# A block of two layers with 32 experts: experts taken by their counts, every second one with 64 places

## The chip, the core and the metric

The kernel runs on one core of a Trainium2 chip. The metric is device microseconds of one execution, the median of three runs. TensorE multiplies, VectorE and ScalarE do the elementwise work, GpSimd issues the indirect transfers, and the SyncE queue (SP) issues the plain ones.

## What is computed

The input is 512 tokens of 1024 features in float32. A first block norms them, mixes them (a chunked mLSTM beside a pooling over windows), and sends each token to 4 of 32 experts. A second block (attention, a spatial gate, a last projection) follows. The change concerns the experts:

```
logits = (xt @ w_router + b_router)
top_vals, top_idx = lax.top_k(logits, 4)         # 4 experts a token, 32 experts
top_gates = jax.nn.softmax(top_vals, axis=-1)
...
gate = minimum(xb @ w_gate[e] + b_gate[e], 7)    # 1024 x 1024 each
up   = clip(xb @ w_up[e] + b_up[e], -7, 7)
y    = (gate * sigmoid(1.702 * gate) * (up + 1)) @ w_down[e] + b_down[e]
out[token] += top_gate * y
```

512 tokens with 4 choices give 2048 rows, 64 to an expert in the mean. The reference with its inputs gives counts from 45 to 109; expert 0 has 80, and of the other experts the sixteen with the fewest rows have 45 to 61.

## The kernel before

**Precision.** Every product of float32 numbers is made of three matmuls in a reduced format: both sides are split into a high part (rounded) and a low part (what is left), and high x high, high x low and low x high are added in PSUM. ScalarE writes the high part of the weights, `WH` (`high`, L937), VectorE subtracts it for the low part, `WL` (`low`, L1251).

**Pieces.** An expert has three weight matrices of 4 MB. Each comes as 4 pieces of 1 MB (256 rows of 1024), so 12 pieces an expert. SP loads a piece into one of 5 ring slots (`load`, L412) as soon as VectorE is done with the slot's last piece. WH and WL have 5 buffers each; `high` waits for TensorE to be done with the piece five before. In program order ScalarE and VectorE stand four pieces ahead of TensorE (`ahead`).

**An expert.** VectorE finds which token rows belong to it: a one-hot of places from the positions `P1` (L1505), a small matmul with the token numbers (`tensor_index`), three operations on the result (L1510 to L1514). GpSimd gathers the rows (`xg`, L1839). TensorE turns them (8 transposes, L692), ScalarE keeps them rounded (`xh`, L1078), VectorE keeps the rest (`xl`, L1518). The first 8 pieces give gate (PSUM banks 0, 1) and up (banks 2, 3), with biases added by four matmuls with one of eight columns (`sel8`). ScalarE applies limit and sigmoid to `eg` (L1087, L1089), VectorE the limit to `eu` and the product (L1524, L1529). The result is turned again (`hh`, `hl`), the down pieces follow in banks 4, 5, ScalarE copies to `ys` (L1095), GpSimd scatters it to `yd` (L1844).

**Order.** All engine programs are written out by hand. TensorE takes gate and up of expert e, then the transposes of e+1, then down of e-1, then the transposes of e's product. Every expert has 128 places, whatever its count, and experts come in the order 0 to 31. If a count passes 128, a loop at the end handles the rest (`further_...`).

**Start.** The counts are known after the last logits: VectorE makes `M16` (who chose whom), TensorE sums positions, VectorE makes `P1`, `cnt`, `DV16`. The biases lie split into three bf16 parts in DRAM (`b3d`), loaded to `b3` in advance.

Of the kernel before, what the change touches and what calls it, by code (L numbers as in the profile page):

```python
# [17 lines left out]
NS = 3  # L18
# [5 lines left out]
IDENT, LTRI, TRII, ONES, CAUS, SEL4, RCP, TOKK, IOTA, IOT1, OVJ, EPS5, EPS6, LIM, LIMS = 0, 128, 256, 384, 512, 640, 1152, 1216, 1232, 1264, 1392, 1395, 1396, 1397, 1398  # L24
NCST = 1400
NV = 15


def constants():
# [33 lines left out]
def program(nc, x, norm1_g, w_in, ig_b, fg_b, conv_w, head_norm_g, pool_w, pool_scale, w_out, norm2_g,  # L63
# [18 lines left out]
    C = place("C", [128, NCST], F32)  # L82
# [43 lines left out]
    b3d = nc.dram_tensor("b3d", [2, 4, 24, D], BF16).ap()  # L126
# [74 lines left out]
    iv = reg("iv", [128, 4], F32, 43)  # L201
    WH += [reg(f"WH{3 + i}", [128, 4, 512], F32R, 53.5 + 16 * i) for i in range(2)]
# [170 lines left out]
    s_eg, s_es, s_eu, s_eh, s_ys = sem("gate_kept"), sem("gate_sigmoid"), sem("up_kept"), sem("glu_ready"), sem("expert_out")  # L373
    s_sp, s_spt, s_spk = sem("weights_spread"), sem("weights_turned"), sem("weights_kept")
# [16 lines left out]
    NI = 3  # L391
    turn_banks = [(4, 7), (5, 6), (4, 7), (5, 6)]
# [14 lines left out]
    def load(n):  # L407
# [4 lines left out]
        S.dma_start(o.rearrange("p a f -> p (a f)") if first <= n < second else o, pieces[n]).then_inc(s_ring[spot[n]], 16)  # L412

    def sync_first():
# [7 lines left out]
        S.dma_start(C[:, IDENT + 128:NCST], cst[:, IDENT + 128:NCST]).then_inc(s_c, 16)  # L422
        S.dma_start(X[:, 3], xv[:, 3]).then_inc(s_x[3], 16)
        for n in range(n_v + 2, second + NS):
            load(n)
# [257 lines left out]
    def tensor_index(q, bank):  # L683
        P.wait_ge(s_oh, q + 1)
        for j in range(4):
            last = mm(PS[:, bank, 0:1], oh[q % NI][:, j], DV16[:, j, q:q + 1], j == 0, j == 3)
        last.then_inc(s_im, 1)

    def tensor_turn8(src):
        pairs_ = src.rearrange("t (c p k) -> t c k p", p=128, k=2)  # L690
        for k in range(8):
            last = P.transpose(PS[:, 6 + k // 4, 128 * (k % 4):128 * (k % 4) + 128], pairs_[:, k // 2, k % 2], ident)  # L692
        last.then_inc(s_tt, 1)

    def tensor_turn_rows(e):
# [8 lines left out]
        tensor_turn8(xg[e % 2])  # L704

    def tensor_turn_mid(e):
        P.wait_ge(s_eh, e + 1)
        P.wait_ge(s_tl, t_mid[e])
        tensor_turn8(eu.rearrange("p h f -> p (h f)"))

    def rows_by_columns(n, kc, b0, hi, lo, turned=0):

        wh, wl = by_rows(WH[buf[n]]), by_rows(WL[buf[n]])
        P.wait_ge(s_lo, n + 1)
        for k in range(2):
# [12 lines left out]
    def tensor_gate_up(e):  # L728
        P.wait_ge(s_th, t_rows[e] + 1)
        for p in range(8):  # L730
# [7 lines left out]
            last = rows_by_columns(n_g[e] + p, kc, 2 * which, xh, xl, 0 if p else t_rows[e] + 1)  # L738
            if p == 3:

                if e:
                    P.wait_ge(s_eu, e)
                else:
                    P.wait_ge(s_bh, 160)
                    P.wait_ge(s_cnt, 1)
                for n in range(4):
                    rows = slice(32 * n, 32 * n + 24)
                    last = mm(PS[:, n, :], sel8[rows, e % 8:e % 8 + 1].broadcast_to([24, 128]), b3[rows, e // 8], n >= 2, n < 2)
            last.then_inc(s_mm, 1)
            if p == 1 and e == 1:  # L750
# [13 lines left out]
    def tensor_down(e):  # L764
# [5 lines left out]
        for p in range(4):  # L770
            rows_by_columns(n_d[e] + p, p, 4, hh, hl, 0 if p else t_mid[e] + 1).then_inc(s_mm, 1)

    def tensor_experts():
        P.wait_ge(s_tall, 16)
        tensor_index(0, 7)
        tensor_turn_rows(0)
        for e in range(E + 1):
# [298 lines left out]
    def scalar_turn8(t, o):  # L1076
        A.wait_ge(s_tt, t + 1)
        A.activation(o, PS[:, 6:8, :].rearrange("p h (k t) -> p (h k) t", k=4), ACT.Copy).then_inc(s_th, 1)  # L1078

    def scalar_gate(e):  # L1080

        A.wait_ge(s_mm, done[n_g[e] + 4])
# [4 lines left out]
        A.activation(eg, PS[:, 0:2, :], ACT.Relu, scale=-1.0, bias=C[:, LIM:LIM + 1]).then_inc(s_eg, 1)  # L1087
        A.wait_ge(s_eg, e + 1)
        A.activation(eg, eg, ACT.Gelu_apprx_sigmoid, scale=-1.0, bias=C[:, LIM:LIM + 1]).then_inc(s_es, 1)  # L1089

    def scalar_out(e):
        if e >= 2:
            A.wait_ge(s_y[e % 2], 16 * (e // 2))
        A.wait_ge(s_mm, done[n_d[e] + 4])
        A.activation(ys[e % 2], PS[:, 4:6, :], ACT.Copy).then_inc(s_ys, 1)  # L1095

    def scalar_experts():
        A.wait_ge(s_h2, 64)
        high(first + NX - 1)
        scalar_turn8(0, xh)  # L1100
        for e in range(E + 1):
            if e < E:
                for p in range(8):
                    high(ahead(n_g[e] + p))
                    if p == 0 and e >= 2:
                        scalar_out(e - 2)
                    if p == 1 and e:
                        scalar_turn8(t_mid[e - 1], hh)
                    if p == 4:
# [4 lines left out]
            else:  # L1114
                scalar_out(E - 2)
                scalar_turn8(t_mid[E - 1], hh)
            for p in range(4):
                if e:
                    high(ahead(n_d[e - 1] + p))
                if p == 1 and e + 1 < E:  # L1120
                    scalar_turn8(t_rows[e + 1], xh)
# [313 lines left out]
    def vector_routing():  # L1435
# [53 lines left out]
        vector_index(0, 7)  # L1489

    def vector_further_count():
        V.wait_ge(s_cnt, 1)
        for j in range(3):
            last = V.tensor_scalar(ovm[:, :, j], cnt, 128.0 * (j + 1), None, ALU.is_gt)
# [594 lines left out]
```

## Time and profile before

| | us |
|---|---|
| median of 3 runs | 1820.58 (1819.94 to 1821.59) |
| the profiled execution | 1819.26 |
| its span | 1817.9 |
| TensorE busy | 1771.9 (97%) |
| VectorE busy | 1394.6 (77%) |
| ScalarE busy | 1174.6 (65%) |
| GpSimd busy | 201.6 (11%) |
| mean DMA rate | 268 GB/s, 487.96 MB |

The experts run from about 235 to 1375 us. Busy times are averages over stages with different limits. A matmul's duration in the profile overlaps with the next one's, so the spacing of starts is what counts, and a TensorE that is 100% busy need not be at its peak. The rows of the trace stand in a section of their own below.

### The profile page before, as it was taken

To read this page: it belongs to the slowest core of one execution; us is meant where nothing else is said; L and a number is where in the kernel's file an instruction comes from. 1 tells how busy PE (TensorE), PEld (TensorE's weight loads), DVE (VectorE), ACT (ScalarE), POOL (GpSimd) and SP (SyncE) were. 2 spreads that over 40 slices of the span, in tenths; PEclk is the share of its full clock that TensorE was granted. 3 is DMA by queue.
4 is the path that set the end of the run, shared out by engine and by line. 5 is a ranking of instruction groups with operands and counts; after the bars stand their busy time and mean duration, and the time that the engine had idled before them with its cause. 6 is when DMAs were issued, how large, how long until landed. Compare 5 with 4: busy or idle time off the path is not lost.

```text
span 1817.9 us, 20788 instructions
## 1 busy us (share of the span) xinstructions
PE 1771.9 (97%) x8267; PEld 1425.1 (78%) x8267; DVE 1394.6 (77%) x1204; ACT 1174.6 (65%) x883; POOL 201.6 (11%) x139
## 2 busy tenths in 40 slices
PE   7999889999999999999999999999998999999998
PEld 5777768888888888888888888888884777778887
DVE  4577679999899999989998998999895524775343
ACT  4354558777777777787777777777773346665232
POOL 1412011112111111211111121111001000000000
PEclk9999989999999999999999999999998999999999
DMA  7412369999999999999999999999995322122221
GB/s 271 125 47 82 131 250 376 369 364 365 386 373 358 380 372 366 368 372 372 366 370 370 373 362 376 368 371 368 374 367 230 128 81 70 47 75 93 93 81 47
DMA packets 96291, 487.96 MB, mean 268 GB/s; under 512 B 14376, under 2 KB 16080, under 8 KB 46272
## 3 DMA queue, kind: packets, MB, share of 16 engines
q1 hardware_dynamic: 81696, 462.64, 67.3%
q0 software_dynamic: 10288, 18.19, 2.7%
q10 hardware_dynamic: 4208, 5.77, 1.0%
q8 instruction: 67, 1.10, 0.2%
q14 instruction: 32, 0.26, 0.0%
HBM read 481.95 MB, written 21.36 MB: 277 GB/s over the span
## 4 chain that ended last, share of the span: by engine, by line
PE 94%; DVE 3%; ACT 2%; issue 1%; DMA 1%; ACTq 0%; SPq 0%; DVEq 0%; POOLq 0%
PE PS L455 87%; PE PS L692 3%; PE PS L872 1%; PE PS L884 1%; DVE WL L1251 0%; PE PS L567 0%; PE PS L865 0%; DMA ring<-in_w_in_dram 0%; PE PS L487 0%; DVE X L1590 0%; DVE Pp L1680 0%; DMA xg<-h2d,tok 0%; ACT Pp L1183 0%; ACT L1181 0%; ACT PH L1186 0%
## 5 line engine op out<-in xcount | busy, mean ns | idle before, releaser
L1251 DVE TENSOR_TENSOR WL<-ring,WH 128x2048 fp32r<-128x2048 f32 x428 | 970.2, 2287 | 246.3 <-ACT WH L937 240.4
L937 ACT ACTIVATE WH<-ring 128x2048 fp32r<-128x2048 f32 x428 | 818.7, 1916 | 350.8 <-PE PS L455 344.9
L455 PE MATMUL PS<-WH,xh 128*128 128x512 f32 x1024 | 326.5, 400 | 2.2 <-ACT xh L1078 2.2
L455 PE MATMUL PS<-WL,xh 128*128 128x512 f32 x1024 | 318.4, 392 | 0.0
L455 PE MATMUL PS<-WH,xl 128*128 128x512 f32 x1024 | 275.6, 391 | 0.0
L455 PEld LDWEIGHTS PS<-WH,xl 128*128 128x128 f32 x1024 | 192.8, 188 | 41.8
L455 PEld LDWEIGHTS PS<-WL,xh 128*128 128x128 f32 x1024 | 192.7, 188 | 41.7
L455 PEld LDWEIGHTS PS<-WH,xh 128*128 128x128 f32 x1024 | 185.7, 189 | 44.1 <-issue 7.2
L1844 POOL DMA_INDIRECT yd<-ys,dst x32 | 68.2, 2131 | 961.7 <-ACT ys L1095 961.7
L455 PE MATMUL PS<-WH,hh 128*128 128x512 f32 x512 | 160.5, 395 | 1.1 <-ACT hh L1078 1.1
L455 PE MATMUL PS<-WL,hh 128*128 128x512 f32 x512 | 158.4, 391 | 0.0
L455 PE MATMUL PS<-WH,hl 128*128 128x512 f32 x512 | 137.5, 390 | 0.0
L455 PE MATMUL PS<-h,WH 128*128 128x512 f32 x288 | 113.4, 394 | 0.0
L455 PEld LDWEIGHTS PS<-WH,hl 128*128 128x128 f32 x512 | 96.1, 188 | 20.6
L455 PE MATMUL PS<-l,WH 128*128 128x512 f32 x288 | 112.2, 390 | 0.0
L455 PE MATMUL PS<-h,WL 128*128 128x512 f32 x288 | 112.1, 389 | 0.0
L455 PEld LDWEIGHTS PS<-WL,hh 128*128 128x128 f32 x512 | 96.1, 188 | 20.2
L455 PEld LDWEIGHTS PS<-WH,hh 128*128 128x128 f32 x512 | 94.1, 189 | 19.4 <-ACT hh L1078 1.3
L1839 POOL DMA_INDIRECT xg<-h2d,tok x32 | 82.8, 2588 | 42.3 <-DVE tok L1514 21.3
L455 PEld LDWEIGHTS PS<-h,WH 128*128 128x128 f32 x288 | 54.1, 188 | 11.8 <-issue 0.2
L455 PEld LDWEIGHTS PS<-h,WL 128*128 128x128 f32 x288 | 54.1, 188 | 11.3
L455 PEld LDWEIGHTS PS<-l,WH 128*128 128x128 f32 x288 | 54.1, 188 | 10.8
(349 smaller groups left out, 2059.3 us busy)
## 6 DMA issues: line engine op xcount, KB each, us to landing
ring<-in_w_gate_dram SPq DMA_DIRECT2D x128, 1024.0 KB, 7.2
ring<-in_w_up_dram SPq DMA_DIRECT2D x128, 1024.0 KB, 7.0
ring<-in_w_down_dram SPq DMA_DIRECT2D x128, 1024.0 KB, 7.9
ring<-in_w_in_dram SPq DMA_DIRECT2D x32, 1024.0 KB, 5.6
ring<-in_w_out_dram SPq DMA_DIRECT2D x8, 1024.0 KB, 5.2
yk<-yd SPq DMA_DIRECT2D x4, 1024.0 KB, 8.4
X<-in_x_dram SPq DMA_DIRECT2D x4, 512.0 KB, 9.6
h2d<-HV ACTq DMA_DIRECT2D x4, 512.0 KB, 2.9
```

The source lines that it names most:

```text
L455: return P.matmul(ps, a, b, start=start, stop=stop)
L692: last = P.transpose(PS[:, 6 + k // 4, 128 * (k % 4):128 * (k % 4) + 128], pairs_[:, k // 2, k % 2], ident)
L872: last = P.matmul(flat[:, OFF[i] + 128 * (i2 - i):OFF[i] + 512 - 128 * i], tri[:, 0 if i2 == i else 1], part[:, OFF[i2]:OFF[i2] + 512 - 12 ...
L884: last = P.matmul(flat[:, OFF[i]:OFF[i] + 512 - 128 * i], kT[r0:r0 + 64, ch, 128 * i:128 * i + 128], nq[r0:r0 + 64, ch, 128 * i:512], star ...
L937: A.activation(WH[buf[n]], ring[spot[n]], ACT.Copy).then_inc(s_hi, 1)
L1251: V.tensor_tensor(WL[buf[n]], ring[spot[n]], WH[buf[n]].bitcast(F32), SUB).then_inc(s_lo, 1)
L1839: G.indirect_dma_start(xg[i], None, h2d, bass.IndirectOffsetOnAxis(tok[:, e:e + 1], 0), bounds_check=T - 1, oob_is_err=False).then_inc(s_x ...
L1844: G.indirect_dma_start(yd, bass.IndirectOffsetOnAxis(dst[:, e:e + 1], 0), ys[e % 2].rearrange("p h f -> p (h f)"), None, bounds_check=T * ...
```

## The change

- A sort on VectorE (`vector_order`) ranks the experts by count, expert 0 forced to be first. Place 2h gets rank h, place 2h+1 rank 16+h: even places have the 16 with the most rows, odd ones the 16 with the fewest. Selections, positions and counts are made again for that order.
- Expert at an odd place (`small`): 64 places. Its turned rows stand as high | low side by side in one tile of 128 columns, so WH meets both in one matmul (128 columns), WL the high ones alone (64 columns): 8 matmuls a piece. What the low rows gave lies in PSUM partitions 64 to 127; ScalarE copies it (`egl`, `eul`, `ysl`), and a matmul pair with a shifted identity (`foldw`) adds it to partitions 0 to 63 (`tensor_fold`). Three folds an expert.
- SP reads the expert's number from SBUF and computes addresses of pieces from it.
- The biases are gathered by row number in the new order (four indirect transfers), and a second table `selz` of columns has zeros on the right half.
- The loop for the rest takes over 128 at even places, over 64 at odd ones.

The core of the diff:

```diff
+    small = lambda e: e % 2 == 1
+    places = lambda e: HALF if small(e) else 128
...
+    def rows_of(w, ex, kc):
+        return w[0, bass.ds(ex, 1), 256 * kc:256 * kc + 256].rearrange("a (p k) f -> p (a k f)", k=2)
+    def sync_experts():
+        for p in range(8):
+            load(n_g[0] + p)
+        S.wait_ge(s_sig, 1)
...
+                ex = S.value_load(sigi[0:1, e:e + 1], min_val=0, max_val=E - 1)
+                for p in range(8):
+                    load(n_g[e] + p, rows_of((w_gate, w_up)[p // 4], ex, p % 4))
...
+        if stacked:
+            if turned:
+                P.wait_ge(s_tl, turned)
+            for w in (wl, wh) if kc else (wh, wl):
+                n = 128 if w is wh else HALF
+                for k in range(2):
+                    kk = 2 * kc + k
+                    for hf in range(2):
+                        last = mm(PS[0:n, b0 + hf, :], hi[:, kk, 0:n], w[:, k, 512 * hf:512 * hf + 512], kk == 0 and w is wh and b0 != 2,
+                                  kk == 7 and w is wh and b0 != 0)
+            return last
...
+    def tensor_fold(b0, lows):
+        for hf in range(2):
+            last = P.matmul(PS[0:HALF, b0 + hf, :], foldw[HALF:128], lows[HALF:128, hf], start=False, stop=True, skip_group_check=True)
...
+            if small(e) and p == 1 and e >= 3:
+                P.wait_ge(s_low, fold["out", e - 2])
+                tensor_fold(4, ysl).then_inc(s_fold, 1)
+            if small(e) and p == 6:
+                P.wait_ge(s_low, fold["gate", e])
+                tensor_fold(0, egl).then_inc(s_fold, 1)
...
+            if p == 0 and small(e + 1):
+                P.wait_ge(s_low, fold["up", e + 1])
+                tensor_fold(2, eul).then_inc(s_fold, 1)
...
+    def scalar_gate_low(e):
+        A.wait_ge(s_mm, done[n_g[e] + 4])
+        A.wait_ge(s_eh, e)
+        A.activation(egl[HALF:128], PS[HALF:128, 0:2, :], ACT.Copy).then_inc(s_low, 1)
...
-                    if p == 4:
+                    if p == (6 if small(e) else 4):
                         scalar_gate(e)
...
+    def vector_order():
+        V.scalar_tensor_tensor(key, cnt, 32.0, late[:, KEYB:KEYB + E], MUL, ADD).then_inc(dv.sem, dv.one())
+        for i in range(4):
+            V.wait_ge(dv.sem, dv.n)
+            V.max(srt[:, 8 * i:8 * i + 8], key).then_inc(dv.sem, dv.one())
...
+        G.indirect_dma_start(b3[:, g], None, b3d.rearrange("w i e (h f) -> (w i e h) f", h=2), bass.IndirectOffsetOnAxis(bidx[:, g:g + 1], 0),
```

How instructions move, at three places. First TensorE, the down pieces of an expert (`hh`, `hl` the turned product, `WH`, `WL` the weights). Before:

```order
L455 MATMUL PS<-WH_56,hh 128x512 [waits weights_low]
L455 MATMUL PS<-WH_56,hh 128x512
L455 MATMUL PS<-WL_59,hh 128x512 x2
L455 MATMUL PS<-WH_56,hh 128x512 x2
L455 MATMUL PS<-WL_59,hh 128x512 x2
L455 MATMUL PS<-WH_56,hl 128x512 x4
```

Now, the last down piece of an expert with 64 places, the transposes of the next, and the first gate pieces of the following small expert with the fold of `ysl`:

```order
L516 MATMUL PS<-WL_59,hh 64x512 [waits weights_low]
L516 MATMUL PS<-WL_59,hh 64x512 x3
L516 MATMUL PS<-WH_56,hh 128x512 x4
L755 MATMUL PS<-C,eu 128x128 [waits expert_turned_low,glu_ready]
L755 MATMUL PS<-C,eu 128x128 x7
L516 MATMUL PS<-WH_57,xh 128x512 [waits weights_low,expert_turned_low,gate_kept,expert_turned_high]
L516 MATMUL PS<-WH_57,xh 128x512 x3
L516 MATMUL PS<-WL_60,xh 64x512 x4
L516 MATMUL PS<-WL_177,xh 64x512 [waits weights_low]
L516 MATMUL PS<-WL_177,xh 64x512 x3
L516 MATMUL PS<-WH_175,xh 128x512 x4
L769 MATMUL PS<-ysl,foldw 64x512 [waits lows_kept]
```

Twelve matmuls of a piece became eight, and a fold that waits for ScalarE came in behind the second piece.

Second ScalarE, from the copy of `hh` to the copy for `up` (the `WH` rows are high parts, one a piece). Before:

```order
L937 ACTIVATE WH_57<-ring_52 128x2048 [waits matmul_groups,ring_1_landed]
L1095 ACTIVATE ys_153<-PS 128x1024 [waits matmul_groups,rows_0_scattered]
L937 ACTIVATE WH_159<-ring_53 128x2048 [waits matmul_groups,ring_2_landed]
L1078 ACTIVATE hh<-PS 128x1024 [waits expert_turned]
L937 ACTIVATE WH_160<-ring_54 128x2048 [waits matmul_groups,ring_3_landed]
L937 ACTIVATE WH_58<-ring_55 128x2048 [waits matmul_groups,ring_4_landed]
L937 ACTIVATE WH_56<-ring_51 128x2048 [waits matmul_groups,ring_0_landed]
L1087 ACTIVATE eg<-PS,C 128x1024 [waits glu_ready,matmul_groups]
```

Now, in an expert with 64 places:

```order
L1186 ACTIVATE hh<-PS 128x1024 [waits expert_turned]
L1042 ACTIVATE WH_57<-ring_52 128x2048 [waits matmul_groups,ring_1_landed]
L1223 ACTIVATE ys_154<-PS 64x1024 [waits lows_folded,rows_1_scattered]
L1042 ACTIVATE WH_175<-ring_53 128x2048 [waits matmul_groups,ring_2_landed]
L1191 ACTIVATE egl<-PS 64x1024 [waits glu_ready,matmul_groups]
L1042 ACTIVATE WH_176<-ring_54 128x2048 [waits matmul_groups,ring_3_landed]
L1042 ACTIVATE WH_58<-ring_55 128x2048 [waits matmul_groups,ring_4_landed]
L1042 ACTIVATE WH_56<-ring_51 128x2048 [waits matmul_groups,ring_0_landed]
L1211 ACTIVATE eg<-PS,C 64x1024 [waits glu_ready,lows_folded]
L1213 ACTIVATE eg<-eg,C 64x1024 [waits gate_kept]
L1042 ACTIVATE WH_57<-ring_52 128x2048 [waits matmul_groups,ring_1_landed]
L1195 ACTIVATE eul<-PS 64x1024 [waits matmul_groups]
```

The copies of low halves stand between the high parts, and `eg` and `ys` each stand two pieces later than before.

Third VectorE at the start, behind the index of expert 0 (`iv`, `dst`, `tok`). Before, the next low part follows `tok` at once:

```order
L1514 TENSOR_SCALAR tok<-dst 128x1 [waits vector_step]
L1251 TENSOR_TENSOR WL_60<-ring_52,WH_57 128x2048 [waits weights_high,rows_0_gathered]
L1518 TENSOR_TENSOR xl<-PS,xh 128x1024 [waits expert_turned_high]
L1505 TENSOR_SCALAR oh_156<-iot_73,P_71 128x128 x4
L1505 TENSOR_SCALAR oh_157<-iot_73,P_71 128x128 x4
```

Now the sort stands there (its last rows; nine more come ahead of them):

```order
L1639 TENSOR_SCALAR ki<-ki 128x32 [waits vector_step]
L1641 TENSOR_SCALAR sigf<-ki 128x2x16 [waits vector_step]
L1643 CAST sigi<-sigf 128x32 [waits vector_step]
L1644 TENSOR_TENSOR eqr<-sigf,mf 128x512
L1646 TENSOR_TENSOR t_171<-sigf,sel_64 128x32
L1649 TENSOR_REDUCE M_133<-eqr 128x128 [waits vector_step]
L1650 TENSOR_REDUCE bf<-t_171 128x4
L1651 TENSOR_TENSOR e2r<-eqr,C 128x512
L1654 TENSOR_SCALAR bidx<-bf,late 128x4 [waits vector_step]
L1656 TENSOR_REDUCE DV_72<-e2r 128x128
L1386 TENSOR_TENSOR WL_60<-ring_52,WH_57 128x2048 [waits weights_high,rows_0_gathered]
L1698 TENSOR_TENSOR xl<-PS,xh 128x1024 [waits expert_turned_high]
```

Behind `xl` the positions and counts are made a second time, ahead of the one-hots.

## Rows read from the trace of the kernel before

**Rows 1.** Page, busy tenths in 40 slices of the span.

```profile
PE   7999889999999999999999999999998999999998
DMA  7412369999999999999999999999995322122221
```

**Rows 2.** Windows: busy of PE, PEld, DVE, ACT, POOL; clock, DMA share, GB/s.

```profile
400.00:500.00 100.00, 100.00 (x474) 81.54 (x473) 91.37 (x67) 78.24 (x49) 14.75 (x6) 1.00 0.97 371
```

**Rows 3.** Chain of waits, 600 to 900: start, us, engine, count.

```profile
690.36 22.66 PE PS L455 x104
725.86 22.66 PE PS L455 x104
```

**Rows 4.** Waits, 400 to 1300, then SP's: us, times, longest.

```profile
ACT WH L937 <- PE PS L455: 197.2, 202, 1.8
```
```profile
SPq L410 <- DVE WL L1251: 1512.2, 419, 33.3
```

**Rows 5.** Timeline of TensorE: starts of two gate pieces.

```profile
802.19 0.62 PE L455 MATMUL PS<-WH,xh 128*128 128x512 f32 x2
...
804.91 0.62 PE L455 MATMUL PS<-WH,xh 128*128 128x512 f32 x2
```

**Rows 6.** Groups by form, 400 to 1300: busy us, mean ns.

```profile
L1251 DVE TENSOR_TENSOR WL<-ring,WH 128x2048 fp32r<-128x2048 f32 x305 | 691.1, 2287 | 76.7 <-ACT WH L937 76.2
L937 ACT ACTIVATE WH<-ring 128x2048 fp32r<-128x2048 f32 x305 | 584.4, 1917 | 199.2 <-PE PS L455 197.2 <-DMA ring<-in_w_down_dram 1.4
L1839 POOL DMA_INDIRECT xg<-h2d,tok x25 | 68.0, 2720 | 7.6 <-issue 7.6
L1095 ACT ACTIVATE ys<-PS 128x1024 f32<-128x1024 f32 x26 | 26.2, 1007 | 0.0
```

**Rows 7.** DMA view, 400 to 1300, then 60 to 180: median us to landing.

```profile
DMA packets 51070, 333.08 MB, mean 370 GB/s; under 512 B 8830, under 2 KB 8830, under 8 KB 12069
ring<-in_w_gate_dram SPq DMA_DIRECT2D x100, 1024.0 KB, 7.2
```
```profile
ring<-in_w_gate_dram SPq DMA_DIRECT2D x4, 1024.0 KB, 5.2
```

**Rows 8.** Windows inside experts: last columns clock, DMA share, GB/s.

```profile
418.00:439.00 21.00, 21.00 (x100) 17.29 (x100) 18.67 (x13) 16.74 (x11) 0.00 (x0) 1.00 1.00 392
439.00:451.00 12.00, 12.00 (x59) 10.04 (x58) 11.27 (x7) 9.50 (x7) 4.92 (x2) 1.00 0.91 317
451.00:475.00 24.00, 24.00 (x115) 19.36 (x114) 21.67 (x19) 18.60 (x12) 0.00 (x0) 1.00 1.00 404
```

**Rows 9.** Timeline of VectorE and of ScalarE, 470 to 512.

```profile
472.62 1.22 DVE L1518 TENSOR_TENSOR xl<-PS,xh 128x1024 fp32r<-128x1024 f32 x1
473.76 1.21 DVE L1529 SCALAR_TENSOR_TENSOR eu<-eu,eg 128x1024 f32<-128x1024 f32 x1
```
```profile
476.63 1.92 ACT L937 ACTIVATE WH<-ring 128x2048 fp32r<-128x2048 f32 x1 [0.81 <-PE PS L455]
```

**Rows 10.** Timeline of VectorE at the start of the experts.

```profile
223.35 0.68 DVE L1477 TENSOR_TENSOR e<-eq,C 128x512 f32<-128x512 f32 x1
...
226.45 0.16 DVE L1512 SCALAR_TENSOR_TENSOR dst<-PS,iv 128x1 int32<-128x1 f32 x1
226.64 0.15 DVE L1514 TENSOR_SCALAR tok<-dst 128x1 int32<-128x1 int32 x1
...
231.99 2.29 DVE L1251 TENSOR_TENSOR WL<-ring,WH 128x2048 fp32r<-128x2048 f32 x1 [5.20 <-DMA xg<-h2d,tok]
```

**Rows 11.** Chain of waits, 1330 to 1395: the last down pieces.

```profile
1364.23 11.19 PE PS L455 x48
```

**Rows 12.** Windows outside the experts: busy, clock, DMA share, GB/s.

```profile
225.00:230.00 5.00, 0.25 (x4) 0.19 (x4) 1.26 (x8) 1.86 (x2) 1.13 (x1) 0.50 0.07 10
...
1394.00:1401.00 7.00, 6.99 (x17) 3.04 (x16) 2.56 (x3) 2.59 (x5) 1.04 (x1) 0.98 1.02 426
...
1408.00:1415.00 7.00, 4.97 (x14) 2.55 (x13) 6.01 (x9) 2.97 (x7) 0.00 (x0) 0.76 0.09 9
...
1499.00:1506.00 7.00, 5.28 (x30) 4.56 (x30) 4.89 (x6) 3.87 (x4) 0.00 (x0) 1.00 0.05 5
```

More of the change, by code:

```diff
@@ L391, in program @@
     NI = 3
+    small = lambda e: e % 2 == 1
+    places = lambda e: HALF if small(e) else 128
+    fold = {}
+    for e in range(1, E + 2, 2):
+        for what, e_ in (("out", e - 2), ("gate", e), ("up", e)):
+            if 0 < e_ < E:
+                fold[what, e_] = len(fold) + 1
     turn_banks = [(4, 7), (5, 6), (4, 7), (5, 6)]
@@ L404, in spread_out, with load @@
         return V.tensor_reduce(o, e2, AX, ADD)
-    def load(n):
+    def load(n, piece=None):
         if prior[n] >= 0:
@@ L411, in load @@
         o = ring[spot[n]]
-        S.dma_start(o.rearrange("p a f -> p (a f)") if first <= n < second else o, pieces[n]).then_inc(s_ring[spot[n]], 16)
+        S.dma_start(o.rearrange("p a f -> p (a f)") if first <= n < second else o,
+                    pieces[n] if piece is None else piece).then_inc(s_ring[spot[n]], 16)
+    def rows_of(w, ex, kc):
[4 more added lines that the diff above has]
+        S.wait_ge(s_sig, 1)
+        ex = 0
+        for e in range(1, E + 1):
+            last_ex = ex
+            if e < E:
+                ex = S.value_load(sigi[0:1, e:e + 1], min_val=0, max_val=E - 1)
+                for p in range(8):
+                    load(n_g[e] + p, rows_of((w_gate, w_up)[p // 4], ex, p % 4))
+            for p in range(4):
+                load(n_d[e - 1] + p, rows_of(w_down, last_ex, p) if e > 1 else None)
     def sync_first():
@@ L421, in sync_first @@
         S.dma_start(X[:, 2], xv[:, 2]).then_inc(s_x[2], 16)
-        S.dma_start(C[:, IDENT + 128:NCST], cst[:, IDENT + 128:NCST]).then_inc(s_c, 16)
+        S.dma_start(C[:, IDENT + 128:NC1], cst[:, IDENT + 128:NC1]).then_inc(s_c, 16)
         S.dma_start(X[:, 3], xv[:, 3]).then_inc(s_x[3], 16)
-        for n in range(n_v + 2, second + NS):
+        for n in range(n_v + 2, first):
+            load(n)
+        sync_experts()
+        for n in range(second, second + NS):
             load(n)
@@ L737, in tensor_gate_up @@
                     P.wait_ge(s_eg, e)
-            last = rows_by_columns(n_g[e] + p, kc, 2 * which, xh, xl, 0 if p else t_rows[e] + 1)
+            last = rows_by_columns(n_g[e] + p, kc, 2 * which, xh, xl, 0 if p else t_rows[e] + 1, small(e))
             if p == 3:
@@ L1115, in scalar_experts @@
                 scalar_out(E - 2)
-                scalar_turn8(t_mid[E - 1], hh)
+                scalar_turn8(t_mid[E - 1], hh, E - 1)
             for p in range(4):
+                if p == 0 and small(e):
+                    scalar_up_low(e)
                 if e:
```

242 lines of the change are left out of this document (186 added, 56 removed).

## The prediction

> **What bounds the kernel now.** I read the page's slices first. From about a tenth to three quarters of the span every slice has TensorE at 9 tenths and the DMA engines at 9 [rows 1]; two resources are near their ends at once, so a gain on one may be met by the other. Next the windows: in the middle of the stage TensorE is busy 100 of 100 us at full clock, VectorE 91, ScalarE 78, and the DMA engines' share is 0.97 at 371 GB/s [rows 2]. The chain of waits then says who is last: it runs through TensorE alone, and its pieces repeat every 35.50 us [rows 3]. One expert is 35.5 us, 32 of them 1136 us of the 1817.9. The waits agree: ScalarE's copies wait for TensorE 197 us in 900 [rows 4], 202 times, while no landing stands among the long waits. TensorE sets the pace; transfers are late nowhere.
>
> What it does in 35.5 us: 12 pieces of weights, each 12 matmuls, from 802.19 to 804.91 in 2.72 us, so 0.227 apart [rows 5]; 12 x 2.72 is 32.6, and the two turns of 8 transposes each, the four bias matmuls and the index make the remaining 2.9.
>
> **How far the others are from their ends.** VectorE: 0.915 of 35.5 is 32.5 us an expert, 12 x 2.29 of it low parts [rows 2, 6]. ScalarE: 0.78 of 35.5 is 27.7. DMA: 333.08 MB in 900 us [rows 7] is 13.14 MB an expert. How fast could it come? Within each expert the rate has two levels: 21 to 24 us at some 400 GB/s with the share at 1.00, then 12 us at 317 with the share at 0.91 [rows 8]. Four high stretches in a row lie between 392 and 404, and their mean is 398. At 398 GB/s an expert takes 33.0 us. The low stretches begin where VectorE has operations of 1.2 us beside the low parts, two in a row from 472.62 and one shortly before [rows 9], so that the five ring slots come free late. That the queue is mostly full shows in the landing, too: 7.2 us in this stretch against 5.2 us for the same megabyte where the ring is quiet [rows 7].
>
> Here the Trainium skill speaks against the change. *DMA: Bandwidth & Descriptors*, section Specifications, gives a core's HBM limit as about 358 GB/s; by that the 370 of now is already the end, and the change is worth nothing. The trace has 404 over 24 us, so as a limit it is passed. A later section of the page (on iDMA beside SDMA) has a load stream alone at 408.7 GB/s; by that an expert would take 32.2 us.
>
> **The change part by part.**
>
> TensorE, an expert with 64 places. A piece goes from 12 matmuls to 8: high weights meet high and low rows in one product of 128 columns, low weights the high rows in one of 64. All still stream 512 columns, so I take 0.227 each: 48 fewer are -10.9 us. The transposes have 64 columns: still 16, with half to stream, so between nothing and half of what two turns take (8 transposes are about 0.9, from the 2.9 above less bias and index): I take -0.9. Three folds of 2 matmuls: +1.4. So 35.5 - 10.4 = 25.1, and a pair of experts 60.6 instead of 71.0. If TensorE stayed the bound, this were -16 x 10.4 = -166 us. It can't: DMA needs 2 x 33.0 = 66.0 a pair.
>
> VectorE: two low turned parts go from 1024 to 512 elements (1.22 to about 0.68, the row of a 128x512 operation [rows 9, 10]), -1.1, and the one-hots about -0.2: 31.1 for such an expert, mean 31.8. ScalarE: the two turned copies go from 1.0 to 0.6, -0.8; three copies of low halves come, at the 1.0 of the `ys` copy [rows 6], +3.0: 29.9, mean 28.8. Neither passes 33.0, but VectorE then has 96% to do of a stage at 33.0, and the stretches where it lags are those in which the DMA starves.
>
> So what holds a pair? In the run of 12 pieces with 64 places TensorE has slack, needing about 25 of 33 us, and the DMA sets the pace. In the next 12 pieces, with 128 places, TensorE still needs the old 35.5, less the turns that are now half: 35.2. TensorE may lag by up to 5 pieces of WH, and it enters this run some 4 behind, since the glu of the expert comes on VectorE only after the low part of piece 13 and TensorE's turn waits for it. There is room for one piece, not for several. Bounds of a pair: 66.0 if the buffers smooth all and the dips go; 71.0 if each stall of VectorE and the new hand-overs eat the rest. The nearest rows are 33.0 for the small one and 35.2 for the large one: 68.2, or 34.1 an expert. 32 x (35.5 - 34.1) = -45 us.
>
> The new waits. Three times for such an expert TensorE waits for a low copy of ScalarE, which stands behind a high copy: at most 1.92 + 1.0 + the landing for which that copy waits. In the run with slack this costs nothing (8 us of slack, three waits of about 2). The exception is the fold of `up`, which stands after the first large piece; what queues behind it is three large pieces, the turn of the glu and the next expert's first piece, and ScalarE waits for those only from 5 pieces on. I cost it at 0 to 1 us a pair, inside the bounds above. ScalarE's gate copy moves from after piece 4 to after piece 6; its reader (the glu) comes 7 pieces later.
>
> SP: one register load per expert and a few register instructions ahead of each load of a piece. The trace has no such load on SP. SP waits 1512 us in all for VectorE [rows 4], 419 times, 3.6 us each: below nothing the cost can't be, and a slot that lies free 0.3 us longer would at worst cost a tenth of a transfer, 0.3 us a piece. With two other transfers in flight it costs nothing, and I take 0.
>
> Start. The sort of the counts and the new selections stand on VectorE after the index of expert 0, before the third low part: 19 operations. Twelve small ones in a chain at 0.20 (226.45 to 226.64) are 2.4; four with 512 elements at 0.68, 2.7; three small, 0.5: 5.6 us. VectorE idles 5.20 us there, until the rows of expert 0 land [rows 10]. Cost 0.5, plus 0.5 for positions and counts anew, two operations between 0.2 and 0.7 that come in a stretch where TensorE is slow. TensorE's second set of 14 position matmuls lies in the wait for `xh`. The bias gathers on GpSimd, 2.7 us each as its row gathers [rows 6], push the gather of expert 2's rows some 8 us, needed 20 us later: 0. If the chain ran twice as long, +6.
>
> End. The last expert is small: its 4 pieces, 11.19 us now [rows 11], have 32 matmuls for 48, -3.6; a low copy and a fold before the last `ys`, 1.0 + 0.6 + 0.1, come in: -1.9.
>
> Sum: -45 + 1 - 2 = -46. The profiled execution took 1819.26 us (its span 1817.9 and 1.4 around it), 1.3 below the median of 1820.58; 1819.3 - 46 = 1773.
>
> **The rivals.**
>
> A, the DMA is the only limit: dips vanish with TensorE's pace gone from the ring. Pair 66.0: 32 x 2.5 = -80, so 1738. For it: reads of `yk` run at 426 GB/s [rows 12]. Against: VectorE at 96%.
>
> B, most is lost in coupling: the DMA share of 0.965 is taken as work and not rate, so an expert can't pass 0.965 x 35.5 = 34.3, and hand-overs take another 0.4 (two waits of ScalarE on TensorE of 0.8 [rows 9]): 34.7, -26 us, 1793.
>
> C, no gain: the 370 GB/s of the stage is a ceiling for long stretches, high levels being paid by low ones. Then 13.14 MB take 35.5, and only start and end are left: 1818. For it: the levels alternate without exception. Against: the low ones come with a share of 0.91, so the engines idled. (The Trainium skill's figure in *DMA: Bandwidth & Descriptors*, Specifications, would be such an end.)
>
> D, slower: TensorE's granted clock. It is 0.50 where TensorE did next to nothing (225 to 230, busy 0.25 of 5), and at half rate a piece takes twice its 2.72; at 1408 to 1415, busy 4.97 of 7, it is 0.76, while at 1499 to 1506, busy 5.28 of 7, it stays 1.00 [rows 12]. These are the 1.2 and 2.4 GHz levels. In the small run it would be busy 25 of 33, as in the last of these, but in gaps of under 1 us. If the small run fell to half, its 25 us became 50, and a pair 50 + 37 = 87: +256 us. It is slower than before as soon as over a third of the small run goes at half clock (25 x 4/3 + 37 is 70).
>
> E, the change doesn't do what it says: if one of the 16 smaller experts had over 64 rows, the loop at the end would run. From the reference with its inputs the largest of them has 61. Under 1 in 100.
>
> **How the numbers follow.** Forecast 0.48; A, and faster still, 0.18; B 0.22; C 0.05; D and other losses 0.07. Two runs of this kernel can tell apart 0.2%, 3.6 us. Faster: 0.48 + 0.18 + 0.22 and a little of C, 0.89; same 0.04; slower 0.07. The range reaches from A to between B and C: 1735 to 1806.
>
> **What would show it.** TensorE's mean busy time in the stage falls from 100 to about 90 of 100, its matmuls on rows of 64 places are 8 a piece, 0.23 apart, at clock 1.00. GB/s in the stage rises from 370 to about 385, share to 0.98 or more; VectorE to 93 to 95 of 100. The chain of waits leaves TensorE for landings and VectorE's low parts in the small runs. ScalarE's wait for TensorE shrinks from 197 us to under 100, and waits for landings appear. It is wrong if the rate doesn't pass 370, if the clock falls, or if TensorE's waits on the folds reach 5 us an expert.

## The result, and the profile after

The changed kernel takes 1804.92 us (median of 4 runs, 1799.80 to 1807.08) where the kernel before takes 1821.09 on the same chip (4 runs, 1819.94 to 1822.52). The ratio is 0.991, 95% interval 0.988 to 0.993: 16 us faster, where 46 were forecast. The direction was right, the size of the main term was not; the time lies at the slow edge of the stated range of 1735 to 1806.

The slices of the page, beside [rows 1]:

```profile
PE   7999879999999998998989998999988999999998
DVE  4567689899899989988989998999875524775343
DMA  7311369999999999999999999999985422122221
```

The middle of the stage in windows (busy of PE, PEld, DVE, ACT, POOL; granted clock, DMA share, GB/s), beside [rows 2, 7]:

```profile
400.00:500.00 100.00, 92.30 (x424) 65.37 (x422) 92.42 (x69) 86.18 (x57) 15.15 (x6) 1.00 0.99 386
400.00:700.00 300.00, 278.78 (x1264) 200.87 (x1262) 274.90 (x200) 247.07 (x160) 44.70 (x18) 0.99 0.98 377
700.00:1000.00 300.00, 277.18 (x1249) 202.19 (x1248) 270.24 (x197) 247.17 (x159) 41.47 (x16) 0.98 0.97 376
```

TensorE has room now (93 of 100 us; about 90 were forecast). Its clock has not quite stayed: the mean is 0.98, because of short stretches at 0.50 that are shown below. And the first 100 us flatter: over the long windows the rate is 377 GB/s, up from 370, not 385 or more, and no engine is at its end. VectorE is at 91%, ScalarE at 82%, the DMA engines at 0.97.

The chain of waits has left TensorE alone (94% of it before, 58% now). These are shares of the whole span. First the page's shares, then a part of the chain in order of time (start, us, what):

```profile
PE 58%; DVE 19%; DMA 8%; issue 8%; ACT 7%; SPq 0%; DVEq 0%; ACTq 0%; POOLq 0%
```
```profile
450.81 10.19 DMA ring<-in_w_gate_dram
...
461.02 1.93 ACT WH L1042
...
465.19 1.02 DVE eu L1708
...
466.32 2.28 DVE WL L1386
468.60 0.60 DVE xh L1696
469.20 1.13 DVE eu L1714
470.33 8.82 DVE WL L1386 x4
...
479.27 9.12 DMA ring<-in_w_down_dram
...
494.49 0.29 ACT eul L1195
...
506.77 23.05 PE PS L516 x104
...
575.46 24.66 PE PS L516 x104
```

The 104 matmuls in one piece, which [rows 3] show in every expert, stand only in the experts with 128 places now: 23 to 25 us of each 70. In the rest of a pair of experts the chain goes round the ring: VectorE's low part frees a slot, a transfer of 9 to 10 us fills it, ScalarE copies the high part, VectorE works off four low parts that had piled up behind its side operations, a slot comes free. In that part none of the links is a resource at its end; together they are a loop.

The two pieces of 104 matmuls differ by 1.6 us, and that is TensorE's clock. Windows inside the second:

```profile
577.00:580.00 3.00, 3.00 (x8) 2.33 (x8) 3.00 (x2) 0.01 (x1) 2.94 (x1) 0.50 0.63 205
580.00:583.00 3.00, 3.00 (x14) 2.46 (x14) 1.84 (x2) 2.54 (x3) 2.68 (x2) 1.00 0.96 284
```

Windows of 1 us from 400 to 1300 show eight such stretches at 0.50 (the lower of the two levels, 1.2 GHz), each about 3.4 us long and none in the same windows of the kernel before. The seven between 430 and 1270 all lie where TensorE works off 12 pieces for 128 places (the large runs below), and each begins less than 3 us behind the end of a wait of TensorE of 1.0 to 2.7 us: four behind a wait for `xl`, three behind one for the low copy `eul`.

The waits from 400 to 1300 (us, times, longest), beside [rows 4]:

```profile
ACT WH L1042 <- PE PS L516: 115.9, 129, 3.9
DVE WL L1386 <- ACT WH L1042: 80.7, 86, 1.8
ACT WH L1042 <- DMA ring<-in_w_down_dram: 27.3, 22, 2.6
PE PS L769 <- ACT eul L1195: 21.7, 13, 2.7
PE PS L516 <- DVE oh L1681: 15.8, 12, 1.3
PE PS L755 <- DVE eu L1714: 10.5, 13, 1.2
```

ScalarE's wait for TensorE fell from 197.2 to 115.9 us (under 100 was expected) and waits for landings appeared, as the prediction had it. TensorE now waits itself, 0.8 to 1.7 us at a time in the mean, for a low copy, for the one-hots and for the glu. These are small, but the low copy's wait falls in the run where it was to have no slack to lose.

TensorE in a small run, and the hand-overs after it (timeline):

```profile
460.44 1.17 PE L755 MATMUL PS<-C,xg 64*128 64x64 f32 x8
461.54 1.19 PE L516 MATMUL PS<-WH,hh 128*128 128x512 f32 x4
462.57 2.00 PE L516 MATMUL PS<-WL,hh 128*64 128x512 f32 x8
464.41 1.09 PE L516 MATMUL PS<-WH,hh 128*128 128x512 f32 x4
...
483.44 0.24 PE L516 MATMUL PS<-DV,oh 128*128 128x1 f16 x4 [1.31 <-DVE oh L1681]
...
490.28 1.20 PE L755 MATMUL PS<-C,xg 128*128 128x128 f32 x8 [0.28 <-issue]
491.23 0.70 PE L516 MATMUL PS<-WH,hh 128*128 128x512 f32 x2
...
495.56 0.68 PE L769 MATMUL PS<-eul,foldw 64*64 64x512 f32 x2 [1.32 <-ACT eul L1195]
...
505.64 1.14 PE L755 MATMUL PS<-C,eu 64*128 64x64 f32 x8 [0.97 <-DVE xl L1698]
```

A small piece takes 1.84 us (462.57 to 464.41), the 8 x 0.23 of the prediction. Eight transposes of 64 columns hold TensorE from 460.44 to 461.54, 1.10 us; eight of 128 columns hold it 0.95 (490.28 to 491.23): half the columns save nothing, they cost a little more.

From the starts of the turns of `xg` the two kinds of run can be measured apart. I call large the run from a turn with 128 places to the next (12 pieces for 128 places), small the other. Over 430 to 1270 the large run takes 40.65 us in the mean (11 of them, 39.5 to 42.4), the small 29.36 (12 of them, 27.4 to 30.2): 70.0 a pair, 35.0 an expert, 35.49 before. The prediction had 35.2 and 33.0. The large runs with a stretch at 0.50 take 41.1 in the mean (7), those without 39.9 (4). Over the whole stage the turn of expert 0 begins 1.2 us later than before (233.25 for 232.01) and that of expert 31 15.6 us earlier (1300.25 for 1315.86): 16.8 us over 31 experts, 0.54 each.

A small run and the large one behind it, as windows (columns as above):

```profile
460.44:490.28 29.84, 27.05 (x126) 17.60 (x125) 29.42 (x22) 25.18 (x17) 2.96 (x2) 1.00 0.98 372
490.28:529.76 39.48, 37.19 (x171) 29.11 (x171) 34.68 (x25) 32.40 (x22) 9.40 (x2) 1.00 0.96 386
```

TensorE is busy 27.05 us of the small run, where the prediction had 25.1, and 37.19 of the large one, where it had 35.2.

### The profile page after: what moved, and what is told of

It is laid out like the page before. It is cut to its first block, busy times and chain, and to the rows that moved or that the text cites. A ratio compares the mean times of both kernels' runs of the same rounds, so it can differ in the third digit from the quotient of the medians.

```text
span 1805.7 us, 20193 instructions
## 1 busy us (share of the span) xinstructions
PE 1684.4 (93%) x7609; PEld 1258.7 (70%) x7609; DVE 1380.5 (76%) x1226; ACT 1212.3 (67%) x931; POOL 229.4 (13%) x143
## 4 chain that ended last, share of the span: by engine, by line
PE 58%; DVE 19%; DMA 8%; issue 8%; ACT 7%; SPq 0%; DVEq 0%; ACTq 0%; POOLq 0%
PE PS L516 52%; DVE WL L1386 12%; DMA ring<-in_w_down_dram 7%; ACT WH L1042 4%; DVE eu L1708 2%; DVE eu L1714 2%; PE PS L977 1%; PE PS L755 1%; DMA ring<-in_w_gate_dram 1%; PE PS L989 1%; ACT eg L1211 1%; ACT eul L1195 1%; DVE xl L1698 1%; DVE xh L1696 1%; PE PS L628 0%
## 5 line engine op out<-in xcount | busy, mean ns | idle before, releaser
L516 PE MATMUL PS<-WH,xh 128*128 128x512 f32 x1024 | 309.1, 403 | 2.2 <-DVE xh L1696 1.5
L516 PE MATMUL PS<-WL,xh 128*64 128x512 f32 (+1 forms) x1024 | 300.9, 398 | 0.0
L516 PEld LDWEIGHTS PS<-WL,xh 128*64 128x64 f32 (+1 forms) x1024 | 164.0, 164 | 72.4 <-issue 9.0
L2039 POOL DMA_INDIRECT yd<-ys,dst x32 | 94.6, 2956 | 924.3 <-ACT ys L1223 924.3
L516 PE MATMUL PS<-WL,hh 128*64 128x512 f32 (+1 forms) x512 | 149.4, 399 | 0.0
L516 PE MATMUL PS<-WH,xl 128*128 128x512 f32 x512 | 140.4, 397 | 0.0
L516 PEld LDWEIGHTS PS<-WH,xl 128*128 128x128 f32 x512 | 98.8, 193 | 21.5
L516 PEld LDWEIGHTS PS<-WL,hh 128*64 128x64 f32 (+1 forms) x512 | 84.5, 165 | 33.3
L516 PE MATMUL PS<-WH,hl 128*128 128x512 f32 x256 | 71.1, 401 | 0.0
L755 PE MATMUL PS<-C,eu 128*128 128x128 f32 (+1 forms) x256 | 38.0, 290 | 22.2 <-DVE eu L1714 12.0
```

Of the source, the lines that this page charges most:

```text
L516: return P.matmul(ps, a, b, start=start, stop=stop)
L755: last = P.transpose(PS[:, 6 + at_ // 512, at_ % 512:at_ % 512 + n], pairs_[0:n, k // 2, k % 2], ident[0:n, 0:n])
L2039: G.indirect_dma_start(yd, bass.IndirectOffsetOnAxis(dst[0:n, e:e + 1], 0), ys[e % 2][0:n].rearrange("p h f -> p (h f)"), None, bounds_che ...
```

## The experiments

Each was run beside the kernel before on its chip (medians 1820.4 to 1820.9 there). Periods are read from the turns of `xg`, as above; each edit is to the changed kernel unless it says otherwise.

**e1, half the transfer.**

```diff
+        src = pieces[n] if piece is None else piece
+        if n_g[1] <= n < second:
+            S.dma_start(o.rearrange("p a f -> p (a f)")[:, 0:1024], src[:, 0:1024]).then_inc(s_ring[spot[n]], 16)
+            return
```

> The changed kernel with every piece of experts 1 to 31 loaded by half (4 KB of 8 KB a partition; the other half of the slot keeps old numbers). All instructions stay. Theory R (the transfers and their five slots hold the pace since TensorE has slack): one expert falls from 35.0 us to what the engines give, about 32, so near 1805 - 90 = 1715. Theory V (VectorE's side operations hold it) and theory H (TensorE's waits for the low copies and folds hold it): no change, 1795 to 1805.

Measured: 1762.22 us, ratio 0.968 (0.965 to 0.971). The period is 33.3 us (37.4 large, 29.3 small). Windows:

```profile
400.00:700.00 300.00, 288.46 (x1325) 209.05 (x1326) 286.25 (x208) 260.03 (x169) 48.74 (x18) 1.00 0.64 207
```

With the DMA engines at 0.64 an expert still takes 33.3 us: the engines by themselves, with their waits on each other, are no faster than the forecast's DMA limit of 33.0. VectorE is at 95%.

**e3, half of VectorE's low parts.**

```diff
+            m = 2 if n_g[1] <= n < second else 4
+            V.tensor_tensor(WL[buf[n]][:, 0:m], ring[spot[n]][:, 0:m], WH[buf[n]][:, 0:m].bitcast(F32), SUB).then_inc(s_lo, 1)
```

> The changed kernel with VectorE's low parts of the experts' pieces cut to half the columns (1.15 us for 2.29; TensorE multiplies old numbers in the other half). Theory V: an expert falls by several us, to DMA's 33 or below, 1740. Theory R: a slot comes free 1.1 us sooner of a loop of some 14 us, so the rate rises by a few per cent at most, 1770 to 1790. Theory H: within 5 us of 1805.

Measured: 1750.38 us, ratio 0.961 (0.959 to 0.964), period 33.0. Windows and DMA view:

```profile
400.00:700.00 300.00, 288.57 (x1321) 211.56 (x1320) 178.44 (x208) 259.93 (x169) 21.36 (x19) 0.99 1.00 395
700.00:1000.00 300.00, 292.64 (x1349) 216.17 (x1348) 178.27 (x210) 260.55 (x169) 20.94 (x18) 0.99 1.00 400
```
```profile
ring<-in_w_gate_dram SPq DMA_DIRECT2D x104, 1024.0 KB, 9.6
```

With VectorE at 59% the DMA share is 1.00 and the period is the 33.0 us that the prediction worked out from [rows 7, 8]: the 398 GB/s hold over long windows too (395 and 400 over 300 us each), and with five slots only this run, with VectorE's low parts cut, reached them.

**e5, both cuts.**

> The changed kernel with both cuts of e1 and e3: pieces loaded by half and low parts over half the columns. What is left is TensorE with its waits and ScalarE. Theory two-resources (the stream alone holds 33.0 us an expert, VectorE alone 33.3, and with both at that level and five slots between them they lose 2 us more): without either an expert goes to TensorE's own 31 to 32, 1700 to 1715. Theory H (TensorE's hand-overs are a floor of their own): it stays at 32.5 or above, 1730 to 1750.

Measured: 1731.25 us, ratio 0.950 (0.948 to 0.953), period 32.3. The chain in order of time:

```profile
465.45 10.04 PE PS L519 x48
475.49 0.61 PE PS L772 x2
...
481.84 1.02 ACT eul L1198
...
482.90 0.68 PE PS L772 x2
483.58 8.38 PE PS L519 x36
491.96 1.10 PE PS L758 x8
493.06 23.02 PE PS L519 x104
...
530.03 1.07 PE PS L519 x4
```

From 465.45 to 530.03 a pair takes 64.6 us of TensorE and its hand-overs, not 60.6. The two turns of 64 columns were to save 0.9 and cost 0.5 instead (1.10 each from start to start, where one of 128 columns takes 0.87), three folds take 1.8 rather than 1.4, and one wait for a low copy stays even here (1.1). The remaining 1.1 lies in small amounts over the pieces and the bias. The large run takes 38.1 here, the small one 26.5. So TensorE's own end, hand-overs included, is at 32.3 us and not at 30.3.

**e2, the gathers and scatters gone**, transfers of 1 KB in their place (`yd` is filled with constants ahead of the experts, by transfers on SP).

```diff
+        if e >= 3:
+            G.dma_start(xg[i][0:16, 0:16], h2d[0:16, 0:16]).then_inc(s_xg[i], 16)
+            return
...
+        if e < E - 2:
+            G.dma_start(yd[16 * e:16 * e + 16, 0:16], ys[e % 2][0:16, 0, 0:16]).then_inc(s_y[e % 2], 16)
+            return
```

> The changed kernel without the row transfers: from expert 3 on the gather moves 16 pieces of 64 B instead of rows, and the scatter likewise for all but the last two experts (yd is filled early with constants in a stretch with an idle DMA). Theory R, if the indirect transfers cost the weight stream more than their bytes (the low stretches of the rate lie on them): 12.58 MB at 400 GB/s are 31.5 us, bounded by the engines at about 33, so 1735 to 1750. Theory R by bytes alone (4% fewer): 33.7 an expert, about 1765. Theories V and H: within 5 us of 1805.

Measured: 1784.46 us, ratio 0.980 (0.977 to 0.983), period 34.0 for 35.0. In the changed kernel they are this queue (packets, MB, share of 16 engines; 400 to 1300):

```profile
q0 software_dynamic: 5680, 12.97, 3.9%
```

3.9% is 1.4 us of an expert, and the period gives back 1.0. That is no more than their bytes, so no stall of their own shows; and a part of it is the clock, which falls to 0.50 four times here instead of eight.

**e4, no low copies and no folds.** The three copies, the three folds and their waits are taken out; the readers take the unfolded sums.

> The changed kernel without the low copies on ScalarE and the folds on TensorE (the low halves' share of the small experts is left out of the sums). Theory H: the waits of TensorE of about 3 us a pair and the copies' 3 us go, an expert gains 1.5 to 2.5, 1740 to 1760. Theory R: ScalarE has 3 us less in a pair, so slots turn a little faster, 1795 to 1800. Theory V: no change.

Measured: 1806.75 us, ratio 0.993 (0.991 to 0.996), period 35.1: taking the folds out brings back nothing of the 30 us. Windows:

```profile
400.00:1300.00 900.00, 826.76 (x3675) 619.83 (x3674) 812.38 (x579) 691.55 (x436) 122.84 (x51) 0.95 0.97 374
```

ScalarE is freed of 50 us in 900 and the period doesn't move. TensorE's waits for `eul` (21.7 us) are gone, but those for `xl` grow from 9.2 to 37.2. The run doesn't show that the folds are free, though: the clock is 0.95 against 0.98, with 29 stretches at 0.50 for the eight of the changed kernel. Large runs with one such stretch take 40.1 us here and 41.1 there, so 1 us a pair may be hidden.

**e6, four slots in the ring; e12, the same in the kernel before.**

```diff
-    spot = [n % NR if n < second else (second + (n - second) % NS) % NR for n in range(NP)]
+    spot = [n % NR if n < first else (n - first) % 4 if n < second else (second + (n - second) % NS) % NR for n in range(NP)]
```

> The changed kernel with four ring slots for the experts in place of five. Theory two-resources with too few slots between: a slot's loop of 14 us loses one of five, an expert goes from 35.0 to 38 or more, above 1900. Theory V or H: the slots matter little, below 1825.

> The kernel before the change with four ring slots for the experts. TensorE holds its pace there at 35.5 us, the changed kernel with four slots took 37.5: if slots and not TensorE hold that, this kernel comes to 37 to 38.5 too, 1870 to 1915. If TensorE's even pace spares slots: below 1850.

Measured: 1889.85 us, ratio 1.037 (1.034 to 1.040), and 1855.35, ratio 1.019 (1.017 to 1.021), the one a little under what was expected, the other between its two cases. The periods are 37.5 and 36.5. One slot fewer costs the changed kernel 85 us and the kernel before 35; at four slots the change loses. Windows of the two, in that order:

```profile
400.00:1300.00 900.00, 805.32 (x3539) 585.27 (x3539) 770.03 (x557) 695.55 (x445) 105.31 (x48) 0.96 0.94 351
```
```profile
400.00:1300.00 900.00, 882.86 (x4144) 713.01 (x4143) 801.82 (x565) 681.75 (x420) 120.71 (x50) 1.00 0.95 360
```

The slot isn't all of the 85: TensorE spends 79 us at 0.50 here and 27 in the changed kernel, which can be worth up to 26 us. The kernel before keeps 1.00.

**e9, a sixth slot from expert 3 on; e13, the same in the kernel before.** The slot lies in two halves where space is free, so it takes two transfers, two copies and two subtractions a turn.

```diff
+    ring5 = [place("ring5a", [128, 2, 512], F32, B3), reg("ring5b", [128, 2, 512], F32, 48)]
...
+    spot = [n % NR if n < six else (5, *((six + i) % NR for i in range(NR)))[(n - six) % 6] if n < second else (second + (n - second) % NS) % NR for n in range(NP)]
```

> The changed kernel with a sixth ring slot from expert 3 on, in two halves of 4 KB a partition that lie free by then (two transfers, two copies and two subtractions for its pieces). Theory two-resources with too few slots between: a fourth slot more was worth 2.5 us an expert (four against five), a sixth should give back 0.5 to 1.2 of the 2 us between 35.0 and 33.0: 1770 to 1790. If five are enough and VectorE's order decides: within 5 us of 1805.

> The kernel before with the sixth ring slot from expert 3 on, as in the run of six slots of the changed kernel. If the slot only pays where the expert period is no longer set by TensorE, TensorE still holds 35.5 us an expert here and the time is 1816 to 1822 us. If the slot by itself gives what the changed kernel gained by it, about 1.35 us an expert over some 28 experts, it is 1780 to 1785 us, and the change in the order of the experts would be worth little beside it.

Measured: 1765.79 us (1764.26 to 1770.55), ratio 0.971 (0.969 to 0.973), period 33.4 (37.4 large, 29.5 small). The kernel before with it takes 1822.04, ratio 1.001 (1.000 to 1.002), period 35.5 as ever. Windows of the two, in that order:

```profile
400.00:1300.00 900.00, 861.15 (x3931) 626.38 (x3930) 853.55 (x654) 775.69 (x553) 150.08 (x52) 1.00 0.99 389
```
```profile
400.00:1300.00 900.00, 900.00 (x4258) 736.15 (x4257) 824.49 (x625) 704.76 (x483) 125.08 (x51) 1.00 0.97 370
```

And one large run of e9:

```profile
485.70:523.00 37.30, 37.04 (x170) 29.09 (x170) 34.46 (x27) 30.35 (x22) 8.64 (x2) 1.00 1.01 411
```

The slot takes 39 us off the changed kernel and nothing off the kernel before. With six slots the change is worth 56 us, with five 16, with four it costs 34. This version is faster than both kernels. TensorE is busy 37.04 of 37.30 us in its large run, so that run is at TensorE's own end. The clock falls to 0.50 once in 900 us here and eight times with five slots; at 1.1 to 1.6 us each, 8 to 11 of the 39 us come by that way.

**e7, the sort alone** (every expert keeps 128 places; order, addresses from registers and gathered biases stay).

```diff
-    small = lambda e: e % 2 == 1
+    small = lambda e: False
```

> The changed kernel with 128 places for every expert: the sort, the addresses from a register, and the gathered biases stay; the stacked halves, the low copies and the folds go. All theories: TensorE holds the pace at 35.5 us as before the change; the start costs 1 to 2 us. 1821 to 1824. If the addresses cost SP something that shows, above 1826.

Measured: 1819.22 us (8 runs), ratio 0.999 (0.998 to 1.001), period 35.49. **e11, piece addresses fixed in the program**, no register load on SyncE (so the weights are those of other experts than the rows ask for):

```diff
-                    load(n_g[e] + p, rows_of((w_gate, w_up)[p // 4], ex, p % 4))
+                    load(n_g[e] + p)
```

> The changed kernel with the pieces' addresses fixed in the program (weights of the expert by its old number, so not the one that its rows ask for); SP loads no register. Theory two-resources: a slot's loop gets shorter by what SP's instructions took, at most 0.3 us of 14: 1795 to 1803. If SP's part were large: below 1790. If it is nothing: 1803 to 1807.

Measured: 1804.67 us, ratio 0.992 (0.990 to 0.994), the changed kernel's own time. The order by itself changes nothing that can be measured, and the register loads, which the prediction put at nothing, cost nothing.

**e8, the one-hots on GpSimd, an expert ahead; e10, the same with six slots.**

```diff
+    def gpsimd_one_hot(q):
...
+        for j in range(4):
+            last = G.tensor_scalar(oh[q % NI][:, j, 0:n], iot16[:, 0:n], P1[:, j, q:q + 1], None, ALU.is_equal)
```

> The changed kernel with the one-hots of experts 3 to 31 on GpSimd instead of VectorE, an expert ahead. Takes 0.7 us an expert from VectorE and the wait of TensorE of 1.3 us for it in each small expert. Theory two-resources: -0.4 to -0.7 us an expert, 1783 to 1792. Theory R (transfers alone): no change. Should the engines get in each other's way in SBUF, slower: above 1810.

> Six slots and the one-hots on GpSimd together. With the slots no longer short VectorE's 0.7 us an expert should count: 3 to 10 us below the run with six slots alone. If VectorE isn't near its end: the same as that.

Measured: 1804.15 us, ratio 0.990 (0.988 to 0.993), and 1770.68, ratio 0.973 (0.971 to 0.975). The whole gains nothing: VectorE loses about 0.8 us of work an expert and TensorE a wait of 1.3 us in each small one, but with five slots the time stays, and with six the median is 5 us above e9. The group of e8, by line, and TensorE at the start of the experts:

```profile
L2041 POOL TENSOR_SCALAR oh<-iot,P 128x64 f16<-128x64 f16 (+1 forms) x92 | 126.8, 1390 | 1.0
```
```profile
257.36 0.26 PE L516 MATMUL PS<-DV,oh 128*64 128x1 f16 x4 [3.75 <-POOL oh L2041]
```

An operation of 0.23 to 0.29 us on VectorE takes 1.39 on GpSimd, beside a VectorE that is busy nine tenths of the time. The traces show where the gain goes. At the start TensorE waits 3.75 us for the one-hots, and the turn of expert 3 begins at 329.9 instead of 323.2 (in e10 at 329.4, in e9 at 322.1). From there to the turn of expert 31 it is 965.7 us in e8 and 977.0 in the changed kernel, 0.40 an expert, the lower end of what was expected (931.6 in e10, 936.6 in e9). So the move pays in the middle of the stage and loses it at the start.

## Why the prediction was wrong in its main term

**The step that failed** is "The nearest rows are 33.0 for the small one and 35.2 for the large one: 68.2, or 34.1 an expert", -45 us. Measured are 29.4 and 40.65, 70.0 a pair. Both terms are off, and in opposite directions.

The large run at 35.2 had TensorE's work too low. TensorE is busy 37.2 us in it, 37.0 in e9, and wherever large and small runs alternate, in the experiments too, no large run is shorter than 37.0. For the pair it is 64.2 us of work instead of 60.6, for the reasons given at e5. The stretches at 0.50, 1.6 us in 7 large runs of 11, make 1.0 a pair. The rest up to 70.0 is 4.8 us of waits; six slots leave 2.7 of them.

The small run at 33.0 was to go at the stream's pace. Twelve pieces in 29.4 us are 429 GB/s, more than the stream gives even in e3, and the windows of the two runs show that it carried 372 in the small one and 386 in the large one, nearly the same. So the small run lives partly on pieces already in the ring and the buffers behind it, and the large run has to bring them back. The pair is what counts, and its bound of 66.0 needed the ring to smooth 11 us between the two runs and TensorE to need no more than 60.6. Neither held.

**Three limits within 1 us, and a loop.** The prediction compared each resource with 33.0 by its busy time alone. The runs put the ends at 33.0 for the stream (e3), 33.3 for the engines without it (e1), 32.3 for TensorE with its hand-overs (e5). No single one explains 35.0. The ring does for the larger part: at 35.0 / 12 = 2.92 us a piece five slots give a slot 14.6 us to be filled, copied, subtracted and issued anew; transfer (7.1 to 8.6 in the median, 9 to 10 where the chain passes), 1.9 of ScalarE and 2.3 of VectorE are 11 to 14, and any queueing behind a side operation comes on top. With four, five and six slots the period is 37.5, 35.0 and 33.4, near its three limits only at the last. That a single cut of either party (e1, e3) brings 1.7 to 2.0 us, and both only 2.7, says the same. The smaller part is the clock: eight stretches at 0.50, at 1.1 to 1.6 us each, are 9 to 13 us of the 900, or 0.3 to 0.5 an expert. They are all but gone where the waits are short (one in e1 and one in e9) and more frequent where they are long (e4, e6), so they may follow from the loop; no run changes the clock alone. The kernel before hid this: TensorE at 35.5 was slower than the loop, and one slot more gave nothing (e13).

**The rivals.** B was nearest in size (1793 for 1804.9; C with 1818 is only 1 us further off) and in kind, being about coupling; its working, a share that can't be passed, isn't what happened: the share reaches 1.00 in e3 and 0.99 in e9. A had the ceiling right, with VectorE's 96% as the objection that held. C is refuted: 395 to 400 GB/s over 300 us in e3, 389 over 900 us in e9 with all its work. (The Trainium skill, *DMA: Bandwidth & Descriptors*, section Specifications, has about 358 GB/s as the limit of a core, which its section Bandwidth gives as the share of each when both cores of the HBM domain stream. Here one core runs alone, and the trace of e3 lies 10 to 12% above the figure.) D came in small, and not where it was expected: in the changed kernel the clock falls in the large run and not in the small one, for 3.4 us at a time, and costs 0.3 to 0.5 us an expert. e4 and e6, at 0.95 and 0.96 in the mean, show that more of it is near. E didn't come: the page has 32 gathers of rows, one an expert, so the loop at the end never ran.

**The small terms.** Start: +1 forecast; the first gate matmul is at 236.35 for 235.11, 1.2 later, and the sort's 19 operations end at 233.66 in the wait of [rows 10], 5.8 us long for 5.6 worked out. SyncE's register loads: 0, and 0 (e11). End: -2 forecast, and it is +3.4. From the turn of expert 31 to the end of the last down piece or fold it is 58.6 us for 59.6 before, -1.0: in the last expert TensorE waits 4.19 us for `eul` (to 1334.73) and goes at half clock behind it. After that the next stage gives back 4.4: its first 16 matmuls start after a gap of 3.81 us for which the view names no releaser, and take 13.98 us for 9.09 before, with the clock at 0.79 from 1350 to 1370. Folds: 0 to 1 us a pair forecast; e4 can't tell, its clock differs. The low copy of `up`, named as the exception, is TensorE's largest new wait, 21.7 us in 13 (1.7 a pair).

The two profiled executions are 12.2 us apart: +1.2 at the start, -16.8 in the 31 experts between the turns, +3.4 at the end (the medians are 16 apart). The 30 that failed to come are there to be had: e9 gets 39 with a slot, and lands 7 us from the forecast. That it lands there doesn't make the prediction's sum right: its TensorE term stays 3.6 us a pair too low.

**Still open.** How the 2 us between 33.0 and 35.0 split between stalls behind side operations and the landing time as such; no run separates the two. Whether the stretches at 0.50 would go if only the waits for `eul` and `xl` went. That the large run alone would hold with a smaller imbalance (other places than 128 and 64 in turn) was not tried.

## What to carry to other kernels

When a change takes the slowest engine away, don't take the next lowest busy time as the new pace. Count the loop that a buffer makes (fill, use, free, issue) against the number of buffers, since several resources within a few per cent of each other reach their ends only with buffers to spare. The cheapest test is to take a buffer away: here it cost the old kernel 35 us and the new one 85 (up to 26 of them by the clock), and told that one more would pay in the new kernel alone. And a run of light work followed by one of heavy work is smoothed only over as many pieces as the buffers hold, five ring slots here for twelve pieces. And look at the granted clock in windows of a few us: a mean of 0.98 over the stage hid eight stretches at 0.50, at least seven of them in the large runs.

## What the runs showed of the hardware that was not expected

- Weights stream at 395 to 400 GB/s over 300 us at a share of 1.00 (e3), while the landing of one gate piece grows from 7.2 us [rows 7] to 9.6.
- Eight fp32 transposes of 64 columns hold TensorE 1.10 us from start to start, eight of 128 columns 0.87 (e5).
- TensorE's granted clock fell to 0.50 for about 3.4 us at a time behind waits of only 1.0 to 2.7 us, in a stage in which it was busy 93% of the time. Many waits of the same length had no such stretch behind them.
- GpSimd's scatters take 3.0 us each in the mean (2.2 before), with nobody waiting for them. In e3 and e5, where VectorE's low parts have half their length, the same scatters take 0.97 and the gathers 1.41 and 1.45 (2.46 in the changed kernel). So it is VectorE's work beside them that makes them long; by which way was not tested. By line, after and before:

```profile
L2039 POOL DMA_INDIRECT yd<-ys,dst x26 | 78.3, 3012 | 755.3 <-ACT ys L1223 755.3
```
```profile
L1844 POOL DMA_INDIRECT yd<-ys,dst x26 | 57.1, 2197 | 786.8 <-ACT ys L1095 786.8
```
